# Router work two tiles behind the products, router weights applied at the experts' eviction, and an adding gather in the last stage

**Trace summary.** One profiled execution on the slowest core, in us unless ns is written; L12 is line 12 of the kernel. 1 busy time (PEld: TensorE's weight loads), 2 busy tenths in 40 slices (PEclk: granted clock), 3 DMA queues, 4 the chain that ended last, 5 costly groups with the idle time before them and its releaser, 6 DMA issues. The chain is left out here.

```text
span 2040.2 us, 30485 instructions
## 1 busy us (share of the span) xinstructions
PE 1695.2 (83%) x11079; PEld 1061.2 (52%) x11079; DVE 736.1 (36%) x1167; ACT 430.6 (21%) x755; POOL 298.7 (15%) x392
## 2 busy tenths in 40 slices
PE   5999999689886988888859999979951999999920
PEld 3444445544443665565549999954431444444400
DVE  2011117355443434334344545424343111111138
ACT  1000003143343222222123333310000111111122
POOL 0000002100001211111021313103340110110034
PEclk8999999767787899999969999989975999999965
DMA  7433420000001999999925454552115899999644
GB/s 305 134 103 107 147 87 24 1 1 0 0 0 53 331 386 387 387 387 387 343 62 135 122 149 119 134 197 73 42 44 203 319 372 362 371 364 367 255 151 146
DMA packets 218794, 385.49 MB, mean 189 GB/s; under 512 B 18221, under 2 KB 110014, under 8 KB 210519
## 3 DMA queue, kind: packets, MB, share of 16 engines
q1 hardware_dynamic: 205560, 336.85, 47.2%
q0 software_dynamic: 8560, 30.97, 4.2%
q10 hardware_dynamic: 4608, 16.78, 2.0%
HBM read 354.48 MB, written 30.07 MB: 188 GB/s over the span
## 5 line engine op out<-in xcount | busy, mean ns | idle before, releaser
L326 PE MATMUL ps<-w_w,g_arena 128*128 128x512 f32 x512 | 228.6, 605 | 8.0 <-issue 4.3
L2121 PE MATMUL ps<-we_w_gu,g_arena 128*128 128x512 f32 x512 | 226.7, 596 | 1.7 <-ACT g_arena L2170 1.0
L1503 PE MATMUL ps<-mix_x_hi,mix_w_hi 128*128 128x352 f32 x576 | 188.8, 328 | 19.4 <-DVE mix_x_lo L1467 17.0
L1503 PE MATMUL ps<-mix_x_hi,mix_w_lo 128*128 128x352 f32 x576 | 187.8, 326 | 0.0
L1503 PE MATMUL ps<-mix_x_lo,mix_w_hi 128*128 128x352 f32 x576 | 187.3, 325 | 0.0
L326 PEld LDWEIGHTS ps<-w_w,g_arena 128*128 128x128 f32 x512 | 97.8, 194 | 127.7 <-issue 126.3
L1133 PE MATMUL ps<-g_ident,sat_k_pg 128*128 128x128 f32 x1024 | 128.7, 280 | 41.6 <-DMA sat_k_pg<-cache_k 37.7
L2121 PEld LDWEIGHTS ps<-we_w_gu,g_arena 128*128 128x128 f32 x512 | 97.8, 191 | 124.7 <-issue 123.6
L1133 PEld LDWEIGHTS ps<-g_ident,sat_k_pg 128*128 128x128 f32 x1024 | 113.6, 143 | 74.4 <-issue 68.9
L1545 DVE TENSOR_TENSOR mix_w_lo<-mix_w_raw,mix_w_hi 128x1024 fp32r<-128x1024 f32 x73 | 125.8, 1754 | 33.2 <-ACT mix_w_hi L1530 25.1
L1678 PE MATMUL ps<-mo_w_o,m_mT 128*128 128x512 f32 x256 | 119.1, 623 | 11.5 <-DMA mo_w_o<-w_o 11.5
(11 more groups left out here) (371 smaller groups left out, 2122.3 us busy)
## 6 DMA issues: line engine op xcount, KB each, us to landing
sat_k_pg<-cache_k SPq DMA_DIRECT2D x256, 256.0 KB, 8.3
sat_v_pg<-cache_v SPq DMA_DIRECT2D x256, 256.0 KB, 8.3
we_w_gu<-w_exp_gate SPq DMA_DIRECT2D x32, 1024.0 KB, 10.2
we_w_gu<-w_exp_up SPq DMA_DIRECT2D x32, 1024.0 KB, 12.2
we_w_dn<-w_exp_down SPq DMA_DIRECT2D x32, 1024.0 KB, 8.9
mix_w_raw<-w_in SPq DMA_DIRECT2D x49, 512.0 KB
g_arena<-w_ada SPq DMA_DIRECT2D x16, 1024.0 KB
y_rows<-g_arena ACTq DMA_DIRECT2D x32, 512.0 KB, 9.3
```

The source lines that it names most:

```text
L326: last = nc.tensor.matmul(ps[:, b, :], g.hT[:, k, t * P:(t + 1) * P], w[s][:, k, :], start=(k == 0), stop=(k == KD - 1))
L1503: last = nc.tensor.matmul(out, w[p][:, at], v[:, x, :], start=(i == 0 and k == 0), stop=(i == len(w_chunks) - 1 and k == 2))
L2121: last = nc.tensor.matmul(ps[:, 2 + s, :], xT[s][:, k, :], w_gu[w][:, :, k * DE:(k + 1) * DE], start=(k == 0), stop=(k == KD - 1))
```

**Starting point.**

| what | value |
|---|---|
| time, median of 3 runs | 2039.28 us (2037.49 to 2039.83) |
| the profiled execution's own time | 2041.98 us |
| its span in the profile | 2040.2 us |
| `mixer_out`, first product to last logits | 1359.9 to 1534.6 us |
| one half product of a full tile at full clock | 7.03 us |
| `route`, DVE's first to last instruction | 1536.5 to 1563.5 us |
| first transposes of `experts` | 1579.7 us |
| `combine`, first gather to DVE's last instruction | 1957.2 to 2035.9 us |
| granted PE clock, 1554 to 1584 us | 0.50 of full speed |
| DMA share, 1560 to 1590 us | 1.01 to 1.03 |

**Task.**

```python
m = (jax.nn.sigmoid(ga) * (a @ w_ao) + jax.nn.sigmoid(gg) * (gm @ w_go)) @ w_o
x = _layernorm(ALPHA * x + (1.0 + g1) * m, ln1_g, ln1_b)
h2 = x * (1.0 + sc2) + sh2
# _moe(h2): group softmax, best group; in it the two best of four experts
tw = tw / jnp.sum(tw, axis=-1, keepdims=True) * pg_top
a = jax.nn.silu(hg) * hu * comb[..., None]        # comb: tw at the two experts, else 0
f = jnp.einsum('nef,efd->nd', a, w_ed)
x = _layernorm(ALPHA * x + (1.0 + g2) * f, ln2_g, ln2_b)
```

**Modification.**

`mixer_out` takes the tiles in the order 8, 0, 1, ..., 7 (position n, tile `ORDER[n]`). PE's router work for position n - 2 is placed around the second half product of position n. POOL makes `h2` for all but the last position; for that one DVE does it. In `route` a third list is made by matmuls in full F32: the weight of every slot. In `experts` the copies of the result out of PSUM become multiplications by that weight. `combine` keeps nine tiles of y: the first row of a token is gathered into its tile, and the second is added to it by a gather with `compute_op=ADD`, except for tile 0, which DVE adds. The multiplication by g2 moves from POOL to DVE; ACT and DVE no longer weight.

```diff
# mixer_out, PE
+                for n in range(NT):
+                    product(n, 0)
+                    if n >= LAG:
+                        if n == LAG:
+                            pe.wait_ge(wr_in, 32)
+                        transpose_h2(n - LAG)
+                    if n == 0:
+                        pe.wait_ge(w_in[1], 16)
+                    product(n, 1)
+                    if n >= LAG:
+                        route(n - LAG)
+                    if n > LAG:
+                        add_quarters(n - LAG - 1)
+                for n in range(NT - LAG, NT):
+                    transpose_h2(n)
+                    route(n)
+                    add_quarters(n - 1)
...
# mixer_out, DVE, behind the loop over positions
+                link(nc.vector.tensor_tensor(r[:], g.x1[:, t, :], mod("sc2", t), ALU.mult))
+                nc.vector.tensor_tensor(h_t[b][:].rearrange("p (k q) -> p k q", k=KD), r[:].rearrange(by_k, k=KD),
+                                        mod("sh2", t).rearrange(by_k, k=KD), ALU.add).then_inc(h2_done[b], 1)
...
# route, PE
                 last.then_inc(listed, 1)
+                pe.wait_ge(weights_placed, 2)
+                for n in range(2 * NT):
+                    last = nc.tensor.matmul(ps[:, 3, 0:SLOT_TILES], at_row[:, n, :].bitcast(F32), weight_in_tile[:, n, :],
+                                            start=(n == 0), stop=(n == 2 * NT - 1))
+                last.then_inc(weights_listed, 1)
...
# route, DVE
+                link(v.tensor_tensor(p_top[:], p_top[:], valid[:].unsqueeze(2), ALU.mult))
...
+                for i in range(2):
+                    at = slice(i * NT, (i + 1) * NT)
+                    v.tensor_tensor(weight_in_tile[:, at, :], in_tile[:, at, :],
+                                    g.weight[:, i, :].unsqueeze(2).to_broadcast([P, NT, SLOT_TILES]), ALU.mult)\
+                        .then_inc(weights_placed, 1)
                 dve.wait_ge(listed, 1)
                 v.tensor_copy(g.slot_list[:], ps[:, 2, 0:SLOT_TILES])
+                dve.wait_ge(weights_listed, 1)
+                v.tensor_copy(g.slot_weight[:], ps[:, 3, 0:SLOT_TILES])
...
# experts, both halves of the result (DVE the first, ACT the second)
-                copy(y[s][:, half * 512:(half + 1) * 512], ps[:, 6 + half, :]).then_inc(y_copied[half][s], 1)
+                weigh(y[s][:, half * 512:(half + 1) * 512], ps[:, 6 + half, :], g.slot_weight[:, bass.ds(W * it + r, 1)])\
+                    .then_inc(y_copied[half][s], 1)
...
# combine, POOL
+                AHEAD = 3
+                gather(y[:, 0, :], 0, 0, first_in[0])
+                gather(y_other[:], 1, 0, both_in[0])
                 nc.gpsimd.memset(eps[:], EPS).then_inc(eps_set, 1)
+                for t in range(1, AHEAD):
+                    gather(y[0:TILE_ROWS[t], t, :], 0, t, first_in[t])
+                for t in range(1, NT):
+                    if t + AHEAD - 1 < NT:
+                        ahead = t + AHEAD - 1
+                        gather(y[0:TILE_ROWS[ahead], ahead, :], 0, ahead, first_in[ahead])
+                    pool.wait_ge(first_in[t], 16)
+                    gather(y[0:TILE_ROWS[t], t, :], 1, t, both_in[t], compute_op=ALU.add)
...
# combine, DVE
+                def residual(t):
+                    rows, at, r = TILE_ROWS[t], slice(t, t + 1), y[0:TILE_ROWS[t], t, :]
+                    dve.wait_ge(both_in[t], 16)
+                    if t == 0:
+                        dve.wait_ge(first_in[0], 16)
+                        link(nc.vector.tensor_tensor(r, r, y_other[:], ALU.add))
+                    link(nc.vector.tensor_tensor(r, r, g.rows["g2"][0 if t < PT else 1][0:rows, :], ALU.mult))
+                    link(nc.vector.scalar_tensor_tensor(out=r, in0=g.x1[0:rows, t, :], scalar=ALPHA, in1=r, op0=ALU.mult,
+                                                        op1=ALU.add, accum_out=total[0:rows, at]))
...
+                for t in range(NT):
                     if t + 1 < NT:
-                        add(t + 1)
+                        residual(t + 1)
+                    normalized(t)
```

More of the change, by code:

```diff
@@ L1630, in mod, with store_h2 @@
             return g.rows[which][0 if t < PT else 1]
+        ORDER = [PT] + list(range(PT))
+        LAG = 2
+        by_k = "p (q k) -> p k q"
         with nc.Block() as block:
-            def store_h2(sp, t):
-                rows, b = TILE_ROWS[t], t % 2
-                sp.wait_ge(h2_done[b], t // 2 + 1)
+            def store_h2(sp, n):
+                t = ORDER[n]
+                rows, b = TILE_ROWS[t], n % 2
+                sp.wait_ge(h2_done[b], n // 2 + 1)
                 sp.dma_start(g.h2_rows[t * P:t * P + rows, :], h_t[b][0:rows, :]).then_inc(h2_out[b], 16)
@@ L1658, in _ @@
                         sp.dma_start(dst, src[0].rearrange("(p k) n -> p k n", p=P)).then_inc(wr_in, 16)
[L1659 to L1662, removed]
+                for n in range(NT):
+                    t = ORDER[n]
+                    rows, b = TILE_ROWS[t], n % 2
+                    if n >= 2:
+                        sp.wait_ge(x1_done[b], n // 2)
                     sp.dma_start(x_t[b][0:rows, :], x_rows[t]).then_inc(x_in[b], 16)
-                    if t >= 1:
-                        store_h2(sp, t - 1)
+                    if n >= 1:
+                        store_h2(sp, n - 1)
                 store_h2(sp, NT - 1)
@@ L1671, in _, with product @@
             def _(pe):
[L1672 to L1675, removed]
+                def product(n, half):
+                    t, b = ORDER[n], n % 2
+                    if n >= 2:
+                        pe.wait_ge(m_read[b], n // 2)
                     for k in range(KD):
@@ L1688, in product, with transpose_h2 @@
                         last.then_inc(m_full[b], 1)
-                def transpose_h2(t):
-                    rows, b = TILE_ROWS[t], t % 2
-                    pe.wait_ge(h2_done[b], t // 2 + 1)
+                def transpose_h2(n):
+                    rows, b = TILE_ROWS[ORDER[n]], n % 2
+                    pe.wait_ge(h2_done[b], n // 2 + 1)
                     for half in range(2):
-                        pe.wait_ge(h2T_copied[half], t)
+                        pe.wait_ge(h2T_copied[half], n)
                         for i in range(4):
@@ L1699, in transpose_h2, with route @@
                         last.then_inc(h2T_full[half], 1)
-                def route(t):
-                    rows = TILE_ROWS[t]
+                def route(n):
+                    rows = TILE_ROWS[ORDER[n]]
                     for half in range(2):
-                        pe.wait_ge(h2T_copied[half], t + 1)
-                    pe.wait_ge(part_copied, t)
+                        pe.wait_ge(h2T_copied[half], n + 1)
+                    pe.wait_ge(part_copied, n)
                     for k in range(KD):
@@ L1711, in route, with add_quarters @@
                     last.then_inc(part_full, 1)
[L1713 to L1717, removed]
+                def add_quarters(n):
+                    rows = TILE_ROWS[ORDER[n]]
+                    pe.wait_ge(part_copied, n + 1)
+                    pe.wait_ge(logits_read, n)
                     nc.tensor.matmul(ps[0:rows, 7, 0:RW], part[:, 0:rows], fold[:], start=True, stop=True)\
@@ L1740, in _, with routed @@
             def _(act):
[L1741 to L1755, removed]
+                def routed(n):
+                    rows = TILE_ROWS[ORDER[n]]
+                    for half in range(2):
+                        act.wait_ge(h2T_full[half], n + 1)
+                        act.wait_ge(part_full, n)
+                        nc.scalar.copy(hT_t[:, 4 * half:4 * half + 4, 0:rows],
+                                       ps[:, 4 + half, :].rearrange("p (k n) -> p k n", k=4)[:, :, 0:rows])\
+                            .then_inc(h2T_copied[half], 1)
+                    act.wait_ge(part_full, n + 1)
+                    act.wait_ge(logits_full, n)
+                    nc.scalar.copy(part[:, 0:rows], ps[:, 6, 0:rows]).then_inc(part_copied, 1)
+                for n in range(NT):
+                    if n >= LAG:
+                        routed(n - LAG)
+                    norm.deviation(nc, act, n, TILE_ROWS[ORDER[n]])
+                for n in range(NT - LAG, NT):
+                    routed(n)
             @block.vector
@@ L1768, in _, with logits @@
                 dve.wait_ge(consts, 2)
-                def logits(t):
+                def logits(n):
+                    t = ORDER[n]
                     rows = TILE_ROWS[t]
-                    dve.wait_ge(logits_full, t + 1)
+                    dve.wait_ge(logits_full, n + 1)
                     nc.vector.tensor_tensor(g.logits[0:rows, t, :], ps[0:rows, 7, 0:NG + NEXP], b_r[0:rows, :], ALU.add)\
                         .then_inc(logits_read, 1)
-                for t in range(NT):
-                    rows, b = TILE_ROWS[t], t % 2
+                for n in range(NT):
+                    t = ORDER[n]
```

(109 more changed lines are left out.)

30 lines of the change are left out of this document (7 added, 23 removed).

**Forecast.** The prediction took PE to pace the mixer's output stage and DVE the last stage. It summed 2039.3 - 20 + 4.5 - 14.5 to about 2009 us, between 1999 and 2022.

**Outcome.** The edit saved 1.6% of the run time.

| | before | after |
|---|---|---|
| median of 4 runs | 2038.79 us | 2006.86 us |
| lowest to highest | 2037.49 to 2039.83 us | 2003.28 to 2008.23 us |
| profiled execution, its own time | 2041.98 us | 2006.11 us |
| span in the profile | 2040.2 us | 2004.2 us |

The ratio is 0.9841 with a 95% interval of 0.9824 to 0.9858: the change makes the kernel 1.6% faster, 31.9 us by the medians. The two profiled executions lie 35.9 us apart by their own times, 36.0 us by their spans.

A forecast was written before the change was run, and what follows sets the result against it.

The forecast's parts named there:

- the largest term: Mixer's output stage: PE's router work waits for POOL's h2, 30.6 us in all; the stage gains about 20 us.
- One tile of distance between products and router work is too short, two leave one stall: Mixer's output stage: two tiles of lag leave PE one stall, at the start, since the sample tile's h2 comes as before.
- Twelve microseconds between tile 1 and tile 7: Mixer's output stage, tile 1's product to tile 7's: 110 us where work needs about 97; 12 us come off.
- Eight to nine microseconds from taking the sample tile first and from DVE making the last `h2`: Mixer's output stage: 34.7 us behind tile 7's product become 16, the front gains about 10; 8 to 9 come off.
- 4.5 us more for the weights' list: Routing stage: 18 full-precision matmuls behind the 4.02 us list take 8 us, partly hidden; the cost is 4.5 us.
- The hiding: Routing stage: 4 of the full-precision matmuls' 8 us hide behind the issue of the weight loads.
- the experts' evictions keep their length: Experts' stage: the evictions take as long as before and stay hidden, so they add no time.
- 14 to 15 us in the last stage: Last stage: a tile falls from 7.36 to about 5.5 us, 17 us less, minus some 3 us waiting for tile 1.
- The mechanism of the long pass: Last stage: DVE's pass is stretched to 2.81 us beside POOL's multiply and falls to 1.28 us without it.
- The way to the other side: Last stage: adding gathers of 12 us each hold it some 110 us, kernel near 2055 us; slower given 0.07.

**Why the prediction was right, and where a step was wrong.**

The prediction said 2009 us (1999 to 2022) and faster with 0.90; measured were 2006.9 us. The sum came out because most terms held, and in part by luck: in the mixer's output stage it took 5.4 us too little off in the middle and 3.0 us too much at the ends, and these errors partly cancel. The reason that it gave for the largest term was incomplete.

**The main cause.** The largest part of the gain is that PE no longer waits in the mixer's output stage. PE waited 30.6 us for POOL's `h2`, and in the middle of the stage `h2` was late because of DVE. Ahead of the two last passes of a tile's norm DVE stood for the logits of two tiles back, in seven of the nine tiles, up to 7.9 us and 43.4 us in all. What it had to do with them is a 0.18 us addition, but PE makes them only behind the next tile's first half product. PE waited for POOL, POOL for DVE, and DVE for PE's own queue; once round took 19.9 us at tile 6: 10.6 on PE, 2.9 on DVE, 6.3 on POOL. With nothing changed but that addition moved behind the norm's last pass, the kernel before took 2021.5 us instead of 2039.3, and its tiles came every 15.6 us as in the changed kernel. With the whole new stage alone it took 2018.7 us.

**One tile of distance between products and router work is too short, two leave one stall.** The effect was as forecast, the cause was not. The prediction took the wait for POOL's `h2` as a matter of distance on PE's queue, and did not follow `h2` one step further back, though the same list of waits has DVE waiting 52.7 us for PE's logits. With one tile of distance kept and only the logits' addition moved, PE waited 11.4 us for `h2`, three times, instead of 30.6 us, eight times, and none of the three lay in the middle of the stage. In the changed kernel DVE takes the logits of three tiles back and waits for them nowhere in the middle. On top of the moved addition the second tile of distance can give at most 2.0 us there: from tile 1 to tile 7 it was 94.9 us with the addition moved alone and 92.9 us with the whole change. No run has the second tile of distance with the addition left at two tiles back.

**Twelve microseconds between tile 1 and tile 7.** This term was mis-sized: 17.4 us came off, 110.3 to 92.9. The prediction gave a tile's router work on PE 2.1 us. That is the sum of the lengths in the timeline (1.04, 0.64 and 0.41 us), but these overlap their neighbours: a tile takes 15.60 us, two half products 14.06 of it, so 1.5 us are left. Over six tiles that is 3.4 us, and the stall that the prediction left in this stretch lies ahead of it. PE was idle for 10.8 us of 110 before, and not at all after, and its granted clock was 0.95 before and 1.00 after, that is 2.4 GHz throughout. Before, three of the four half products that stood behind a 2.4 us wait took 8.5 to 8.7 us instead of 7.0, the longest of them at a granted clock of 0.80, partly at 1.2 GHz.

**Eight to nine microseconds from taking the sample tile first and from DVE making the last `h2`.** Also mis-sized: 5.7 us came. The time behind tile 7's product fell to 16.3 us, where 16 were expected, 18.4 less than before. But the front, from the first product to tile 1, grew by 12.7 us, where about 10 were expected. The sample tile, now first, took 8.0 us of it, 2.0 of them a wait for the second half of the weights; then came the 3.0 us stall of PE ahead of the first transposes, and the half product behind them took 8.8 us instead of 7.1, at a granted clock of 0.80. With the new schedule but the sample tile last, as in the kernel before, the time was 2013.5 us against 2018.7 us with the sample tile first: the order costs 5.2 us by itself. Of the 18.4 us at the end the order gives 7.3, which the front takes back and more; 11.2 come without it. Moving the logits' addition alone gave 5.6 of these; how the rest divides between DVE's `h2` and the second tile of distance was not tried.

**4.5 us more for the weights' list.** The time held: 18 products in full F32 took 7.87 us behind the 4.02 us of the list in reduced precision, both at a granted clock of 0.50, and the experts' first transposes came 4.6 us later behind the slot list. The hiding held too: before, the last issue of a weight load ended 4.0 us behind the slot list's copy and the experts' block opened 3.0 us behind that; after, it opened 2.9 us behind the weights' copy, which comes 7.7 us behind the slot list's. That makes 3.6 us; the prediction's own 8 less 4 is 4, not 4.5. The rest, 1.0 us, is a longer way from the block's opening to the first transposes (9.2 to 10.1 us), for which the prediction gave no reason. That the experts' evictions keep their length was wrong, but small: with a scale they took 0.75 us on DVE and 0.69 us on ACT instead of 0.69 and 0.59. They stayed hidden; the experts' stage grew by 0.6 us of 372.

**14 to 15 us in the last stage.** 16.7 us came. A tile takes 5.3 us instead of 7.36, where 5.5 was expected, and DVE waits 4.8 us for tile 1 where 3 was. The seven periods from tile 1 to tile 8 gave 14.2 us (51.5 to 37.3). Another 2.7 us came at the start, which the prediction did not count: from the first gather to DVE's residual pass on tile 0 it was 13.2 us and is 10.5, as ACT's weighting and POOL's multiply no longer stand between.

The mechanism of the long pass was right: in the kernel before, DVE's pass started at 1989.21 us while POOL's multiply (1988.60 to 1990.94) ran, and ended 1.08 us behind POOL's end; alone it takes 1.28 us. With only the multiply moved from POOL to DVE the pass fell from 2.81 to 1.28 us, a tile from 7.36 to 7.10 us, and the kernel was 3.2 us faster (0.4 to 5.3), although DVE had 1.22 us more to do per tile. The Trainium skill, "SBUF — State Buffer", section "SBUF: two separate sides", states that a DVE operation with two SBUF inputs and a GpSimd operation that reads SBUF share a port pair as an exclusive lock for the whole instruction. The trace agrees but for 0.2 us: the pass ended 1.08 us behind POOL's multiply, not a full 1.28.

**The way to the other side,** adding gathers that take 12 us each one after the other and hold the last stage, did not occur. Behind tile 1 DVE waited for none. With the second row gathered plainly into a buffer and added by DVE, the kernel took 2012.3 us against 2006.9 with the adding gather.

**What to carry to other kernels.**

A wait named for one engine is followed back until it reaches something that works all the time. Here PE waited for POOL, POOL for DVE, and DVE for a result of PE that its queue asked for too early. Moving one 0.18 us instruction a few places down the queue brought 18 us; the rewritten stage brought 21 us, and 26 us with the tiles left in their old order. An engine that paces a stage can gain from taking over work of POOL, if POOL's work ran beside its passes with two operands in SBUF; here that alone was worth some 3 us. A small tile first shortens a tail only by what it does not cost at the front, where weights are still landing and no work is there to overlap with it.

**What the runs showed that I had not expected.**

The adding gathers keep the DMA engines busier than plain ones. In the changed kernel (the table by windows: window, its length, busy time of PE, PEld, DVE, ACT and POOL, granted PE clock, DMA share, GB/s):

```profile
1950.00:1955.00 5.00, 0.00 (x0) 0.00 (x0) 0.24 (x3) 2.82 (x4) 3.84 (x4) 0.50 0.83 138
...
1970.00:1980.00 10.00, 0.00 (x0) 0.00 (x0) 9.76 (x14) 2.47 (x5) 3.50 (x2) 0.50 1.06 265
```

and with the second row gathered plainly:

```profile
1950.00:1955.00 5.00, 0.00 (x0) 0.00 (x0) 3.66 (x6) 2.82 (x4) 2.76 (x2) 0.50 0.89 353
...
1970.00:1980.00 10.00, 0.00 (x0) 0.00 (x0) 9.76 (x12) 1.82 (x4) 2.42 (x2) 0.50 0.55 195
```

In the five microseconds from 1950, with the first adding gather under way, the engines moved 138 GB/s at a share of 0.83, against 353 GB/s at 0.89 with plain gathers. Over the last stage the gathers moved the same 8.65 MB in both kernels, and took 48.5% of the engines' time in 68 us against 33.9% in 74 us. From issue to landing the gathers into the y tiles, nine plain and eight adding, took a median of 8.8 us, against 5.4 and 5.7 us where all are plain.

What reached the path is something else. An adding gather is issued only when the tile's first row has landed, so that of tile 1 was issued at 1947.84 us instead of 1944.67, 3.2 us later, and DVE got tile 1 at 1955.09 instead of 1951.59, 3.5 us later. The slower transfers are hidden behind DVE.

DVE's pass that reorders `h2` (both inputs read with a stride of eight elements, the output written in order) took 2.01 us, where a pass of the same size in order takes 1.22; POOL's took 3.8, its pass in order 2.35.

POOL's work stretched passes of DVE in the mixer's output stage too. In five tiles of the kernel before, DVE's residual pass took 2.1 us instead of 1.23; at tile 6 it ended at 1483.33 us, 1.08 us behind the end of POOL's `h2` at 1482.25. There it cost nothing, as DVE then waited for the logits.
